# A hybrid decoder layer on eight cores: the two wide dilated groups attend over stored tokens instead of projected keys and values

### What does this kernel compute?

```python
DIL_GROUPS = ((128, 1), (512, 4), (2048, 16))   # (window, dilation), 4 heads of 128 each

def dilated_group(q, k, v, window, dil):         # query t attends t, t-dil, ..., t-window
    ...
    s = jnp.einsum('bnqrhe,bnkrhe->bnrhqk', qb, kk).astype(jnp.float32) * scale
    s = s - slopes[:, None, None] * (dil * step).astype(jnp.float32)
    s = jnp.where(valid[:, None, None], s, NEG)
    m = jnp.max(s, axis=-1, keepdims=True)
    p = jnp.exp(s - m)
    den = jnp.sum(p, axis=-1, keepdims=True)
    o = jnp.einsum('bnrhqk,bnkrhe->bnqrhe', (p / den).astype(v.dtype), vv)
    lse = (m + jnp.log(den))[..., 0]
    ...
# layer: h = rmsnorm(x); q, k, v of both branches and two gates are columns of h @ w_in.
# The three dilated groups are mixed per head slot by softmax(lse).
# Then: 8 differential heads over all tokens, gates, branch and output projections,
# cross attention into 256 memory tokens (its keys and values are mem @ w_ckv),
# gated MLP with a causal convolution of width 3, final RMSNorm.
```

### What was edited?

The two wide groups (512, 4) and (2048, 16) no longer project keys and values of the tokens. With q the query, Wk and Wv a head's weights and x the token, q.(Wk x) becomes (Wk' q).x, and Wv (sum p x) takes the place of sum p (Wv x). Their key-weight tiles are transposed on TensorE and multiplied with the queries; scores are taken against the stored tokens, for the far group by residue class modulo 16 and for the middle group by class modulo 4. The tokens are transposed once (16 turns, two a step under one pair of memory values), weighted by the probabilities and then projected. The near group (258 tokens) keeps its projections. The three groups have softmaxes of their own and are mixed by their maxima and denominators during the differential heads. Memory keys and values are interleaved with this work, the first weight ring has 7 tiles (5 before), that of the tail 16 (14 before).

```diff
-RAW = 5
+RAW = 7
-TAIL_RAW = 14
+TAIL_RAW = 16
+EARLY = ([("mk", n) for n in range(4)]
+         + [("q", 2, 0), ("q", 2, 1), ("mk", 4), ("q", 2, 2), ("q", 2, 3), ("mk", 5), ("kt", 2, 0), ("qp", 2, 0), ("mk", 6),
+            ("kt", 2, 1), ("qp", 2, 1), ("mk", 7), ("q", 1, 0), ("q", 1, 1), ("x_sums",), ("mv", 0), ("q", 1, 2), ("q", 1, 3),
+            ("kt", 1, 0), ("qp", 1, 0), ("mv", 1), ("kt", 1, 1), ("qp", 1, 1), ("mv", 2)])
+LATE_VALUES = [("mv", 3)]
...
+            def turn_keys(g, pair):
+                for key in kt_keys(g, pair):
...
+                    for i in range(4):
+                        last = pe.transpose(ps[:, FILL[key] % 2, i * P:(i + 1) * P], tile[:, 4 * half + i, :], idn[:, :])
+                    last.then_inc(pj_ready, 1)
+            def absorb(g, pair):
...
+                for k in range(NK):
+                    for j in range(2):
+                        last = pe.matmul(ps[:, qp_bank(g, pair, k), j * Q:(j + 1) * Q], raw_tile(TILE["kt", g, 2 * pair + j])[:, k, :],
+                                         q_wide[:, g - 1, 2 * pair + j, :], start=True, stop=True)
+                    last.then_inc(qp_full, 1)
...
+            for a in range(4):
+                for k in range(NK):
+                    for r in range(4):
+                        c = 4 * a + r
+                        last = pe.matmul(ps[32 * r:32 * r + 32, SC, a * SLOTS:(a + 1) * SLOTS], qp_far[:, k, 32 * c:32 * c + 32],
+                                         far_tokens(x_raw[:, k, :], c), start=(k == 0), stop=(k == NK - 1),
+                                         tile_position=(0, 32 * r))
...
+            for r in range(4):
+                for k in range(NK):
+                    last = pe.matmul(ps[:, SC + 2 + r // 2, (r % 2) * MID:(r % 2 + 1) * MID], qp_mid[:, k, r * P:(r + 1) * P],
+                                     mid_tokens(x_raw[:, k, :], r), start=(k == 0), stop=(k == NK - 1))
...
+            def token_turn(i):
+                c, half = divmod(i, 2)
+                turn(token_key(i), [x_raw[:, 4 * half + k, c::NB] for k in range(4)])
+            token_turns = [lambda i=i: token_turn(i) for i in range(2 * NB)]
+            for item in LATE_VALUES:
+                mem_values(item[1], token_turns)
...
+            for k in range(NK):
+                for c in range(NB):
+                    last = pe.matmul(out_ap[:, :, c, :], by_token[:, c, cols], pT_far[:, c, :, :], start=True, stop=True)
...
+                for i in range(2):
+                    for j in range(2):
+                        r = 2 * i + j
+                        for s in range(2):
+                            last = pe.matmul(ps[:, mid_bank(k, i), j * width:(j + 1) * width], by_token[:, 4 * s + r, cols],
+                                             pT_mid[:, r, s, 0:width], start=(s == 0), stop=(s == 1))
...
+            for g in (2, 1):
+                for h in range(DIL_H):
+                    for k in range(NK):
+                        last = pe.matmul(pj(key, Q), raw_tile(TILE[key])[:, k, :], (u_far if g == 2 else u_mid)[:, k, h, :],
+                                         start=(k == 0), stop=(k == NK - 1))
...
+            for h in range(DIL_H):
+                project(("nk", h), ("nk", h), NEAR, lambda k: h_hi[:, k, NEAR_FIRST:], lambda k: h_lo[:, k, NEAR_FIRST:], [stats.pop(0)])
...
-            for s in range(DIL_H):
-                n0 = W_DIL + 9 * s
...
-                for key in dil_keys(s, 0, 2):
-                    project(key, n0 + key[2], h_hi, h_lo, dil_part(key)[1], steps)
-                for g in range(3):
-                    project_own(("dq", s, g), n0 + 3 + g)
-                for key in dil_keys(s, 2, 3):
-                    project(key, n0 + 2, h_hi, h_lo, dil_part(key)[1])
```

On VectorE, the eight low halves of x now come between the mixing of tokens and the value projections:

```diff
+            dve.wait_ge(mid_full, 2 * NK)
+            for k in range(NK):
+                low_x(k)
+            for g in (2, 1):
+                for h in range(DIL_H):
+                    key = ("wv", g, h)
+                    dve.wait_ge(pj_ready, FILL[key] + 1)
+                    dve.tensor_copy(parts[:, g, h, :], pj(key, Q)).then_inc(pj_free, 1)
```

More of the change, by code:

```diff
@@ L56 @@
 DIL_N = [S - p for p in DIL_FIRST]
+DIL_KEYS = sum(DIL_N)
 DIL_AT = [sum(DIL_N[:g]) for g in range(3)]
[L58 to L65, removed]
@@ new lines, with place_in_stream @@
+STREAM = stream()
+TILE = {key: n for n, key in enumerate(STREAM)}
+def place_in_stream(key):
+    kind, h = key[0], key[-1]
+    if kind in ("mk", "mv"):
+        return h + (NK if kind == "mv" else 0)
+    at = 2 * NK + 9 * h
+    if kind in ("nk", "nv"):
+        return at + (6 if kind == "nv" else 0)
+    if len(key) == 3:
+        return at + {"kt": 0, "q": 3, "wv": 6}[kind] + key[1]
+    at = 2 * NK + 9 * DIL_H
+    if kind == "gate":
+        return at + 3 * DIFF_H + h
+    return at + 6 * (h // 2) + {"k": (0, 4), "q": (1, 5), "v": (2, 3)}[kind][h % 2]
@@ L83 @@
+PLACE = [place_in_stream(key) for key in STREAM]
+assert sorted(PLACE) == list(range(len(STREAM)))
+W_TAIL = len(STREAM)
 W_BR_DIL = W_TAIL
@@ new lines, in plan @@
+    for item in EARLY:
+        if item[0] == "mv":
+            memory_values(item[1])
+        elif item[0] == "kt":
+            for key in kt_keys(*item[1:]):
+                project(key)
+        elif item[0] == "x_sums":
+            project(item)
+        elif item[0] != "qp":
+            project(item, TILE[item])
+        if item == X_SPREAD:
+            for i in range(2):
+                turn(("x_spread", i))
+    for v, item in enumerate(LATE_VALUES):
+        memory_values(item[1])
+        for j in range(2):
+            for i in range(8):
+                turn(token_key(8 * (2 * v + j) + i))
@@ new lines, in plan @@
+    for i in range(4):
+        turn(("wide", i))
+    for k in range(NK):
+        project(("far", k))
+    for g in (2, 1):
+        for h in range(DIL_H):
+            project(("wv", g, h), TILE["wv", g, h])
+    for h in range(DIL_H):
+        project(("q", 0, h), TILE["q", 0, h])
+    for h in range(DIL_H):
+        project(("nk", h), TILE["nk", h])
+    for g in (1, 2):
+        for name in ("max", "den"):
+            turn((name, g))
+    for h in range(DIL_H):
+        project(("nv", h), TILE["nv", h])
@@ L183, in plan @@
+    turn(("nv", 0))
+    for i in range(3):
+        turn(("np", i))
+    turn(("nv", 1))
+    for name in ("max", "den"):
+        turn((name, 0))
+    turn(("stats_halo",))
+    turn(("nv", 2))
+    turn(("no", 0))
+    turn(("nv", 3))
+    for h in range(1, DIL_H):
+        turn(("no", h))
     for h in range(DIFF_H):
         project(("k", h, 0))
-        project(("q", h), diff_tile("q", h))
-        project(("k", h, 1), diff_tile("k", h))
+        project(("q", h), TILE["q", h])
+        project(("k", h, 1), TILE["k", h])
@@ L219, in plan, with kt_keys, token_key @@
     return fill, turned, done
[L222 to L249, removed]
+def kt_keys(g, pair):
+    return [("kt", g, h, half) for h in (2 * pair, 2 * pair + 1) for half in range(2)]
+def token_key(i):
+    return ("xt", i // 2, i % 2)
 def diff_turns(turn, h):
@@ L728, in dil_out @@
-            def dil_out(s):
-                key = ("do", s)
-                pe.wait_ge(tb_free, TURN[key])
-                pe.wait_ge(dl_turned, 3 * PARTS * (s + 1))
-                for i in range(DIL_BLOCKS):
-                    rows = slice(0, P if i < N_WHOLE else ODD)
-                    turned = dl_pT[:, i, 0:Q] if i < N_WHOLE else dl_pT_odd[rows, i - N_WHOLE, :]
-                    last = pe.matmul(bank(tb(key), Q), dl_v[rows, i, :], turned, start=(i == 0), stop=(i == DIL_BLOCKS - 1))
-                last.then_inc(tb_full, 1)
+                    if between:
+                        between.pop(0)()
@@ new lines, in _ @@
+            last.then_inc(wide_s, 1)
+            for k in range(NK):
+                for j in range(4):
+                    row = x_raw[:, k, :]
+                    tokens = mid_tokens(row, 2 + j, MID_FIRST - 1) if j < 2 else far_tokens(row, 12 + j)
+                    last = pe.matmul(ps[32 * j:32 * j + 32, SC + 1, 0:MID_HALO if j < 2 else SLOTS], q_edge[:, k, 32 * j:32 * j + 32],
+                                     tokens, start=(k == 0), stop=(k == NK - 1), tile_position=(0, 32 * j))
@@ new lines, in stats_turn, with stats_halo, near_values @@
+            def stats_turn(name, g):
+                columns = (dl_max if name == "max" else dl_den)[g]
+                if g == 0:
+                    pe.wait_ge(near_exp, DIL_H + 1)
+                turn((name, g), [columns[:, i:i + 1].to_broadcast([P, P]) for i in range(4)])
+            def stats_halo():
+                turn(("stats_halo",), [column.to_broadcast([P, P]) for column in (near_hmax, near_hden, wide_hmax, wide_hden)])
+            def near_values(s):
+                pe.wait_ge(pj_free, FILL["nv", s] + 1)
+                vT = vT_near[s % 2]
+                turn(("nv", s), [vT[:, HALO:HALO + P], vT[:, HALO + P:NEAR], vT[:, 0:HALO]])
```

(194 more changed lines are left out.)

969 lines of the change are left out of this document (583 added, 386 removed).

### What did one profiled run look like?

One profiled execution on the slowest core, in us unless ns is written; L12 is line 12 of the kernel. 1 busy time (PEld: TensorE's weight loads), 2 busy tenths in 40 slices (PEclk: granted clock), 3 DMA queues, 4 the chain that ended last, 5 costly groups with the idle time before them and its releaser, 6 DMA issues.

```text
span 834.0 us, 12820 instructions; the slowest of 8 cores (823.2 to 834.0 us)
## 1 busy us (share of the span) xinstructions
PE 783.4 (94%) x5424; PEld 714.6 (86%) x5424; DVE 417.5 (50%) x695; ACT 214.3 (26%) x409; POOL 242.6 (29%) x127
## 2 busy tenths in 40 slices
PE   1978889999999999999999999999999899999997
PEld 1868879988988988888888888888999898999986
DVE  5685643443443454454654655645422123467676
ACT  4643102312312311322122122222110112434333
POOL 4743643343343333110510510500010000434453
PEclk9988899999999999999999999999999999999999
DMA  8943741052051051201111111020379995888880
GB/s 259 294 144 102 271 173 48 7 158 70 1 172 56 1 177 51 102 1 51 52 51 51 35 68 51 16 86 26 82 235 327 324 339 223 290 285 318 304 281 25
DMA packets 33257, 116.92 MB, mean 140 GB/s; under 512 B 3504, under 2 KB 5936, under 8 KB 32688
## 3 DMA queue, kind: packets, MB, share of 16 engines
q1 hardware_dynamic: 32336, 110.98, 39.7%
q10 hardware_dynamic: 864, 5.12, 1.8%
HBM read 113.46 MB, written 2.62 MB: 139 GB/s over the span
## 4 chain that ended last, share of the span: by engine, by line
PE 74%; DVE 11%; DMA 5%; issue 3%; SPq 3%; ACT 2%; POOL 1%; DVEq 0%; POOLq 0%; ACTq 0%
PE ps L907 11%; PE ps L609 11%; PE ps L611 10%; PE ps L610 10%; PE ps L627 6%; PE ps L686 5%; PE ps L688 4%; PE ps L687 4%; DMA tail_raw<-w_stream 4%; PE ps L641 2%; PE ps L737 2%; DVE k_lo L1030 1%; PE ps L758 1%; DVE attn L1056 1%; SPq L506 1%
## 5 line engine op out<-in xcount | busy, mean ns | idle before, releaser
L609 PE MATMUL ps<-h_hi,w_hi 128*128 128x512 f32 (+3 forms) x448 | 167.1, 373 | 4.7 <-DVE k_rows L1020 3.8
L611 PE MATMUL ps<-h_hi,w_lo 128*128 128x512 f32 (+3 forms) x448 | 159.6, 356 | 0.0
L610 PE MATMUL ps<-h_lo,w_hi 128*128 128x512 f32 (+3 forms) x448 | 159.6, 356 | 0.0
L558 POOL TENSOR_TENSOR w_lo<-raw,w_hi 128x1024 fp32r<-128x1024 f32 x51 | 135.4, 2660 | 23.4 <-ACT w_hi L1427 20.0
L556 POOL TENSOR_SCALAR w_hi<-raw 128x1024 fp32r<-128x1024 f32 x39 | 46.2, 1183 | 320.7 <-PE ps L688 135.8
L609 PEld LDWEIGHTS ps<-h_hi,w_hi 128*128 128x128 f32 x448 | 86.1, 192 | 17.0 <-DVE k_rows L1020 5.0
L907 PEld LDWEIGHTS ps<-xg,tail_raw 128*128 128x128 f32 x832 | 96.3, 190 | 1.4
L907 PE MATMUL ps<-xg,tail_raw 128*128 128x130 f32 x832 | 97.2, 275 | 0.0
L611 PEld LDWEIGHTS ps<-h_hi,w_lo 128*128 128x128 f32 x448 | 85.9, 192 | 10.6
L610 PEld LDWEIGHTS ps<-h_lo,w_hi 128*128 128x128 f32 x448 | 86.2, 192 | 8.5
L686 PE MATMUL ps<-w_hi,h_hi 128*128 128x256 f32 x256 | 74.1, 289 | 0.7
(11 more groups left out here) (209 smaller groups left out, 1285.5 us busy)
## 6 DMA issues: line engine op xcount, KB each, us to landing
tail_raw<-w_stream SPq DMA_DIRECT2D x102, 512.0 KB, 7.2
raw<-w_stream SPq DMA_DIRECT2D x92, 512.0 KB, 4.8
x_rows<-x SPq DMA_DIRECT2D x8, 512.0 KB, 12.2
attn<-mem SPq DMA_DIRECT2D x2, 512.0 KB, 7.6
mem_keys<-attn ACTq DMA_DIRECT2D x1, 1024.0 KB, 8.1
mem_values<-attn ACTq DMA_DIRECT2D x1, 1024.0 KB, 9.8
mk<-mem_keys SPq DMA_DIRECT2D x1, 1024.0 KB, 21.5
mv<-mem_values SPq DMA_DIRECT2D x1, 1024.0 KB, 19.5
```

The source lines that it names most:

```text
L558: pool.tensor_tensor(lo, raw_tile(n), hi.bitcast(F32), ALU.subtract).then_inc(w_ready, 1)
L609: pe.matmul(out_ap, w_hi[:, place, k, :], hi[:, k, cols], start=(k == 0), stop=False)
L610: pe.matmul(out_ap, w_hi[:, place, k, :], lo[:, k, cols], start=False, stop=False)
L611: last = pe.matmul(out_ap, w_lo[:, place, k, :], hi[:, k, cols], start=False, stop=(k == NK - 1))
```

### What were the times without the change?

| what | value |
|---|---|
| median of 2 runs | 837.33 us (837.25 to 837.4) |
| profiled execution: its own time / span of its slowest core | 835.78 / 834.0 us |
| spans of the 8 cores | 823.2 to 834.0 us |
| TensorE busy | 783.4 us, 94% |
| VectorE / ScalarE / GpSimd busy | 417.5 / 214.3 / 242.6 us |
| mean granted TensorE clock per core | 0.980 to 0.987 |
| DMA | 116.92 MB, mean 140 GB/s |
| chain that ended last, by engine | PE 74%, DVE 11%, DMA 5% |

### What happened to the run time?

Run time went down by 7.6%.

The changed kernel takes 0.9243 of the time of the one before (95% interval 0.9201 to 0.9285), which from 837.4 us is some 774 us; its profiled execution took 773.4 us. Faster by 7.6%, some 63 us; 752 us had been forecast, with a range of 728 to 788.

What follows compares the result with a forecast made beforehand. The prediction took TensorE to bound the kernel where the change acts: 190 us leave, 95 come, 17 are new waits, about 8 fill earlier gaps, so 837 - 86 = 751 us; likeliest 752, range 728 to 788.

Steps and rivals of the forecast that it cites:

- TensorE bounds the kernel in the dilated heads: From 95.7 us the chain of waits is matmuls almost without a gap, 61.8 us a head, 247 us for four.
- some 190 us leave it: Dilated heads: wide split projections (145 us), scores (about 17), 120 transposes and 60 plain matmuls leave TensorE, some 190 us.
- 95 us of plain matmuls and transposes come: New wide-group work on TensorE: 43 us of plain fp32, 38 for far probabilities and scores, 14 for 128 transposes.
- the upper price: Plain fp32 matmuls of 130 columns, 0.224 us each, taken as upper bound for scores and far probabilities: 57 us.
- New waits cost 15 to 20 us: Handover of turned tiles, ScalarE's 16 token copies and VectorE's eight low parts of x add 15 to 20 us.
- The sum of gains and losses: Whole kernel: 190 - 95 - 17, plus about 8, is 86 us less, 837 - 86 = 751.
- 8 filled into gaps: About 8 us of the work is filled into earlier gaps of TensorE and counts as gain.
- Strongest way to the other side: Early stage: chained projection, transposition, copy, absorption, with strided tables, idles TensorE 80 us more; 831 us or above; slower 0.03.
- The differential heads and the tail stay: The stages after the dilated heads, about 495 us, stay as they were.

### Why the forecast had the right direction and too large a gain

**Main cause of the outcome.** The kernel before spends 61.8 us on each of four dilated heads, an estimated 36 of them (from 0.147 and 0.23 us a matmul) on three-pass projections of keys and values of 642 and 1,024 tokens for the two wide groups. The change takes these out and puts plain matmuls against stored tokens in their place. With seven eighths of those projections left out of the kernel before and nothing else altered, a head took 39.3 us and the first differential scores came 92 us earlier on the same core. In the changed kernel they come 61 us earlier, 296.5 instead of 357.6 us on the slowest cores, and the time falls by 63 us, 7.6%. The removal pays for all of it. The new form of the wide groups gives a part back, 28 us of it through two orders of work, ScalarE's rounding of weight tiles ahead of need and VectorE's low parts of x ahead of the value projections: with both altered the kernel took 746.2 us.

**TensorE bounds the kernel in the dilated heads; some 190 us leave it.** That TensorE's work there carries the time was right. That TensorE alone bounds a dilated head was not: without seven eighths of the wide projections (31.5 us) a head gets shorter by 22.5 us only, as TensorE then waits for VectorE's low parts of the keys and for the copies around its transposes. The full change also takes the joint softmax over 1,924 keys off VectorE (busy 417.5 us before, 361.8 after). That this is why it loses less by such waits is argued; no run took the softmax away alone. The forecast hadn't counted VectorE's work in a dilated head, so that the removed work was worth nearly its full time was in part luck.

**95 us of plain matmuls and transposes come.** Short by about 12. At full clock, absorbed queries take 15.4 us (four times 3.85; the first two groups took 5.9 and 6.0, at a lowered clock), middle probabilities 15.0 (eight times 1.88), mixed tokens through the value weights 14.5, the sixteen turns of tokens 7.4 (0.46 each), those of key tiles 7.2. For scores and far probabilities 38 us had been taken; they measured 33 (2.3 of it idle) and 14, together 47. The middle scores were the term that was off: 32 matmuls (64 instructions in the profile, 0.286 us each) took 18.3 us, 0.57 a matmul, where 0.224 had been the upper price. Their tokens lie four float32 apart; read at a step of one or two they went in half of that, 0.144 us an instruction. The Trainium skill, "SBUF — State Buffer", in the section "Door 1: The DMA port swizzle", has the mechanism: SBUF is read by lines of 16 bytes, and two hits in a line are needed for full bandwidth. The runs agree with that sentence: step 2 (two hits a line) is as fast as step 1, step 4 (one hit) takes twice as long, and step 3, at 0.21 us, lies between.

**New waits cost 15 to 20 us.** This is the step that failed, in size and in place. The forecast named three: VectorE's eight low parts of x, ScalarE's sixteen token copies and the two-bank handover of key tiles. The first was right: TensorE stood 7.2 us, its clock fell to 0.83 over that stretch, and interleaving the parts with the projections took some 8 us off. The token copies cost 1.0 us of waiting. The third was a different and larger thing. ScalarE rounds weight tiles in a fixed place of its order, ahead of need; when a tile had not landed, the squares of x behind it waited, VectorE's sums behind those, and the copies of key tiles behind these, so that TensorE idled up to 7.5 us at a time in the early stage, at a granted clock of 0.79 to 0.80. Putting squares and copies first started the scores 13 us earlier. The Trainium skill, "TensorE: Matmul & The Clock Gate", section "Architectural detail: the array is 16× 32×32, not 1× 128×128", calls ScalarE's and VectorE's queues strict FIFO; the traces agree, no square overtook the rounding that waited from 47 to 56 us, while with the order altered three of these squares had started by 42.5 us.

**The sum of gains and losses.** The forecast had 86 us less: 190 leave, 95 come, 17 of waits, 8 filled into gaps. The measured 63 are 23 short of it. About 12 are the underrated plain matmuls, mostly the middle scores. The other 11 are the waits: altering the two orders gave 28 us where 17 had been put. With both altered the kernel took 746.2 us, 6 under the forecast of 752, but that is no proof of the sum, which has 17 us of waits in it: without them it comes to 734, and the 12 above that are again what the plain matmuls cost too much. These shares are differences, and the 746.2 us are one execution; the 190 that leave and the 8 filled into gaps were not measured by themselves.

**Strongest way to the other side: the early chain starves TensorE.** It named the place and the chain, and its sign of trouble (clock loss) came, at some 20 us and not at 80. The strided table loads that it blamed with the rest have a part whose price is open. They take SyncE some 12 us to issue, and a tile that ScalarE rounds next waits behind them. Put four tiles further back they left the time at 776.7 us: the wait moved with them, to the tile that then stood behind them, from 9.0 and 4.6 to 3.5 and 14.5 us. The late tile and ScalarE's order make the stall together; altering the order alone, with the loads in their old place, brought the scores forward by 13 us.

**The differential heads and the tail stay.** From the first differential scores to the end it is 476 us before and 474 after on the slowest cores (479 and 474 by the median). The larger weight ring of the tail, which came with the change, is thus worth some 5 us at most, as far as these differences tell. The larger ring of the early stage was not tested alone.

### What carries over to other kernels?

When a change moves work to a new order, sum each engine's work and also read its program order: an operation done ahead of need, placed in front of one that another engine needs now, turns a late load into a stall of all of them. Put work for others first and work ahead of need last, and put long optional work (here the low parts of x) between the hand-overs of a short loop and not ahead of them. When a wait shows at a load and small loads stand in front of it, move these and look where the wait goes: if it turns up at the tile that now stands behind them, they are still in the way, and the unchanged total doesn't clear them.

### What did the runs show of the hardware?

- The moving operand of plain fp32 matmuls of 160 columns: 16 instructions in 2.3 us at steps of 1 and 2 float32, about 3.3 at a step of 3 and about 4.5 at a step of 4, all at a granted clock of 1.00.
- Scores of 64 columns in four 32-column strips of the array, at a step of 16 float32, passed at 0.033 us an instruction (141 in 4.60 us). Scaled by columns from the 0.144 us of 160 columns at a step of 1, one strip by itself would take some 0.058 us (an estimate), so such strips do overlap. Far probabilities, also 64 columns but with full-width weights, took 0.108 us (16 in 1.73 us).
- A stationary operand read at a step of 8 float32 cost next to nothing: four transposes of stored tokens took 0.44 to 0.47 us, those of unstrided tiles 0.44 to 0.45.
- TensorE's idle spells cost twice. After waits of 3.5 and 3.6 us in the changed kernel the granted clock was 0.50, the lower level of 1.2 GHz, from 49.4 to 54.6 us, and passes over 256 columns went every 0.21 us, where they had gone every 0.12 us before these waits (until 35.5 us, clock 1.00). Over 20 to 62 and 62 to 110 us the clock was 0.80 and 0.79; in the kernel with both orders altered, which waits less there, 0.92 and 0.89.
- Issuing 25 small loads kept SyncE's queue for 9 to 13 us, by core and run, and the weight tile behind them went out only then; with these loads put in front of tile 18 that was 12 us after its ring slot was free.
